# Half of the expert weights requested by GpSimd instead of SyncE in a hybrid layer with 32 experts

## The chip, the cores and the metric

The kernel runs on one core of one Trainium2 chip. The metric is the time of one execution on the device, in microseconds (us). The kernel before was run three times: 1280.94 us in the median, from 1280.16 to 1281.85 us. One further execution was profiled; all rows below come from it.

A core has TensorE (PE in the profile; PEld is its weight load), VectorE (DVE), ScalarE (ACT), GpSimd (POOL) and SyncE (SP). Transfers between HBM and the on-chip memory are done by 16 DMA engines, which take requests from queues. SyncE computes nothing here: it waits for semaphores and requests transfers.

## The reference

The layer first mixes tokens in three ways, and then applies a mixture of experts. Only the second part is touched by the change:

```
x = x + merged @ w_out
h = rmsnorm(x, ffn_norm_g)
logits = h @ w_router + b_router            # 256 tokens, 32 experts
top_vals, top_idx = top_k(logits, 4)
comb = weights of the 4 chosen experts, softmax over them
for e in range(32):
    hid = h @ w1[e] + b1[e]                 # w1[e]: 1024 x 2048 float32, 8 MB
    act = clamped SwiGLU of hid
    y   = act @ w2[e] + b2[e]               # w2[e]: 1024 x 1024 float32, 4 MB
    out = out + comb[:, e] * y
x = x + out
```

All is float32. The reference multiplies every token by every expert; the kernel gathers for each expert the tokens that chose it. The weights of all 32 experts are read once from HBM: 32 x 12 MB.

## The kernel before

**Stages.** The first part (three mixers and the output projection) takes up to about 350 us of the span. Then comes the mixture of experts (function `moe`, first pass), which lasts almost to the end. Experts are handled in pairs. For each expert, the up to 64 gathered tokens (`SLOTS`) are multiplied with w1 (`first_matrix`, matmuls on line 1303, bias on line 1315), VectorE and ScalarE compute the activation, TensorE transposes it (line 1323), multiplies with w2 (`second_matrix`, line 1338), and a scatter (`scatter`, line 1354) adds the result to the accumulators of all tokens. Gathers (line 1277) and transposes of slots (line 1382) lie between. If an expert has more than 64 tokens, further passes under a register condition read weights again; they are not part of what is discussed here.

**Units and the ring.** Expert weights come in 192 units of 2 MB: four units for a w1, two for a w2. They are numbered in the order in which TensorE uses them: w1 of expert 0, w1 of expert 1, w2 of expert 0, and from then on w1 of expert e+1 (4 units) and w2 of expert e (2 units) in turn, ending in w2 of experts 30 and 31. Unit 190 and unit 191, the last two, are w2 of expert 31. A w1 unit puts 16 KB into each of the 128 partitions in one run; a w2 unit puts two runs of 8 KB into each.

A ring of ten places (`UNITS = 10`) holds them: unit u lies in place u % 10. Units 0 to 9 are requested during the first part. From unit 10 on (the ring's second turn), unit u is requested once TensorE has finished unit u - 10. Two semaphores tell that: `used` counts finished units, all but the second w2 unit of an expert, whose end is counted by `y_full`. The TensorE side waits in `arrived` (line 1281) for the semaphore of the place, `landed[u % UNITS]`, which each landed transfer raises by 16.

**Who requests.** Before the change, one loop of SyncE (lines 467 to 474) waits and requests each of units 10 to 191 in order, by `feed`. All transfers of the weights are thus in one queue. GpSimd's program ends with `gained(1, 1)` (line 620), ahead of the experts. The queue of GpSimd carries no transfer at all before the change. The program reserves room in the on-chip memory for descriptors of transfers that a program writes itself, as a GpSimd request needs: `dynamic_dma_scratch_size=512` on line 1931.

The functions that the diff touches:

Of the kernel before, what the change touches and what calls it, by code (L numbers as in the profile page):

```python
# [27 lines left out]
P = 128  # L28
# [13 lines left out]
EXPERTS, TOPK = 32, 4  # L42
SLOTS = 64
UNITS = 10
W1_UNITS, W2_UNITS = 4, 2
# [61 lines left out]
FEED = [(1, 0), (1, 1), (2, 0)] + [f for e in range(1, EXPERTS - 1) for f in ((1, e + 1), (2, e))] + [(2, EXPERTS - 1)]  # L107
FIRST_UNIT = {}
for _m, _e in FEED:
    FIRST_UNIT[_m, _e] = sum(W1_UNITS if _f == 1 else W2_UNITS for _f, _ in FEED[:FEED.index((_m, _e))])  # L110
TOTAL_UNITS = EXPERTS * (W1_UNITS + W2_UNITS)


def hybrid_layer(nc, x, mem, positions, attn_norm_g, mem_norm_g, w_in, b_gate,
# [6 lines left out]
    with ctx:  # L121
# [3 lines left out]
        def sem(name):  # L125
            return ctx.enter_context(nc.semaphore(name))
# [7 lines left out]
        units = [arena[:, kb * KB:(kb + 16) * KB] for kb in UNIT_AT]  # L134
# [164 lines left out]
        out_ready, out_done = sem("out_ready"), sem("out_done")  # L299

        landed = [sem(f"landed{s}") for s in range(UNITS)]
        used = sem("used")
        again = [sem(f"again{s}") for s in range(W1_UNITS + W2_UNITS)]
        w1_again_used, w2_again_used = sem("w1_again_used"), sem("w2_again_used")
        y_full = sem("y_full")
# [19 lines left out]
        def wait_emptied(eng, name):  # L325

            eng.wait_ge(bank_free[BANK[name]], TURN[name])
# [2 lines left out]
        acc = [[ps[:, 2 * t + n, :] for n in range(2)] for t in range(TT)]  # L330
        H0, YB, TB = 4, 6, 7


        @block.sync
        def _(sp):
# [91 lines left out]
            sp.dma_start(wr_sb, w_router.rearrange("(k p) n -> p k n", p=P)).then_inc(wr_in, 16)  # L427
            load_block(17)

            w1v = w_mlp1.rearrange("e (j p i) n -> e j p (i n)", p=P, i=2)  # L430
            w2v = w_mlp2.rearrange("e (u q p i) n -> e u p q (i n)", p=P, q=2, i=2)

            def weights(m, e, j):
                return w1v[e, j] if m == 1 else w2v[e, j]

            def shaped(m, unit):
                return unit if m == 1 else unit.rearrange("p (q n) -> p q n", q=2)

            def feed(u):
                m, e = [f for f in FEED if FIRST_UNIT[f] <= u][-1]  # L440
                sp.dma_start(shaped(m, units[u % UNITS]), weights(m, e, u - FIRST_UNIT[m, e]))\
                    .then_inc(landed[u % UNITS], 16)
# [22 lines left out]
            wait_full(sp, "logit1")  # L465
            sp.dma_start(b2_sb[0:EXPERTS, :], b_mlp2).then_inc(b2_in, 16)
            for u in range(UNITS, TOTAL_UNITS):
                m, e = [f for f in FEED if FIRST_UNIT[f] <= u - UNITS][-1]
                if (m, u - UNITS - FIRST_UNIT[m, e]) == (2, W2_UNITS - 1):
                    sp.wait_ge(y_full, e + 1)  # L470
                else:
                    sp.wait_ge(used, u - UNITS + 1 - sum(1 for x in range(EXPERTS)
                                                         if FIRST_UNIT[2, x] + W2_UNITS <= u - UNITS))
                feed(u)

            sp.wait_ge(count_ready, 1)
            most = sp.value_load(count[0:1, 0:1], min_val=0, max_val=SEQ)
            with sp.Fori(1, PASSES) as p:
                with sp.If(most > p * SLOTS):
                    sp.wait_ge(y_full, p * EXPERTS)  # L480
                    before = (p - 1) * EXPERTS

                    def first_again(e, wait=True):
                        for j in range(W1_UNITS):
                            if wait:
                                sp.wait_ge(w1_again_used, (before + e) * W1_UNITS + (j + 1 - W1_UNITS))
                            sp.dma_start(units[j], w1v[e, j]).then_inc(again[j], 16)

                    def second_again(e, wait=True):
                        for j in range(W2_UNITS):  # L490
                            if wait and j == 0:
                                sp.wait_ge(w2_again_used, before + e)
                            elif wait:
                                sp.wait_ge(y_full, p * EXPERTS + e)
                            sp.dma_start(shaped(2, units[W1_UNITS + j]), w2v[e, j]).then_inc(again[W1_UNITS + j], 16)

                    first_again(0, wait=False)
                    first_again(1)
                    second_again(0, wait=False)
                    with sp.Fori(1, EXPERTS - 1) as e:  # L500
                        first_again(e + 1)
                        second_again(e)
                    second_again(EXPERTS - 1)
# [9 lines left out]
        def _(pool):  # L513
            steps = [0]

            def link(ins):

                steps[0] += 1
                ins.then_inc(pool_step, 1)
                pool.wait_ge(pool_step, steps[0])  # L520
# [25 lines left out]
            for i in range(ROPE_HALF):  # L546
                f = float(np.float32(ROPE_THETA ** (-i / ROPE_HALF)))
# [53 lines left out]
            def gained(t, n):  # L601

                wait_emptied(pool, f"o{t}{n}")
                pool.tensor_tensor(h2[:, t, 512 * n:512 * n + 512].rearrange("p (j i q) -> p j i q", j=2, i=2),
                                   xres[:, t, 512 * n:512 * n + 512].rearrange("p (j q i) -> p j i q", j=2, i=2),
                                   g_ffn[:, 512 * n:512 * n + 512].rearrange("p (j q i) -> p j i q", j=2, i=2),
                                   ALU.mult).then_inc(h2_ready, 1)
# [3 lines left out]
            for t in range(TT):  # L611
                first, second = ss[:, 2 * t:2 * t + 1], ss[:, 2 * t + 1:2 * t + 2]
                if t == 1:
                    gained(1, 0)
                pool.wait_ge(sq_done, 5 + 2 * t)
                link(pool.tensor_scalar(first, first, 1.0 / D, NORM_EPS, ALU.mult, ALU.add))
                pool.wait_ge(sq_done, 6 + 2 * t)
                link(pool.tensor_scalar(first, second, 1.0 / D, first, ALU.mult, ALU.add))
                pool.tensor_tensor(first, first, half[:, 0:1], ALU.pow).then_inc(rstd_done, 1)
                gained(t, 1)  # L620


        @block.scalar
# [281 lines left out]
        def _(pe):  # L905
# [96 lines left out]
            for r in range(4):  # L1002
                for i, (ab, ca) in enumerate(((ab_re, ca_re), (ab_im, ca_im))):
                    for j in range(4):
                        for h in range(2):
                            s, q = slice(STATE * h, STATE * h + STATE), 4 * r + j
# [274 lines left out]
            def arrived(m, e, j):  # L1281

                u = FIRST_UNIT[m, e] + j
                pe.wait_ge(landed[u % UNITS], 16 * (u // UNITS + 1))
                return units[u % UNITS]

            def first_matrix(eg, par, wait_hid, between, expert=None):
# [5 lines left out]
                for k in range(KD):  # L1293
                    if k % 2 == 0 and expert is None:
                        pe.wait_ge(again[k // 2], (eg + (par + 1 - EXPERTS)) * 16)
                        unit = units[k // 2]
                    elif k % 2 == 0:
                        unit = arrived(1, expert, k // 2)
                    w = unit[:, (k % 2) * 2048:(k % 2) * 2048 + 2048]
                    for n in range(2):  # L1300
                        for h in range(2):
                            q = 2 * n + h
                            ins = mm(ps[SLOTS * h:SLOTS * h + SLOTS, H0 + n, :],  # L1303
                                     hgT[:, k, SLOTS * par:SLOTS * par + SLOTS], w[:, 512 * q:512 * q + 512],
                                     start=(k == 0), stop=False, skip_group_check=True)
                    if k % 2 == 1:
                        ins.then_inc(w1_again_used if expert is None else used, 1)
                    if k in between:
                        between[k]()
# [137 lines left out]
        def _(dve):  # L1447
# [198 lines left out]
            for n in range(2):  # L1646
                for t in range(TT):
                    wait_emptied(dve, f"q{n}{t}")
            heads8 = [(t, q_tm[:, t, 512 * n:512 * n + 512].rearrange("p (h d) -> p h d", h=8))
                      for n in range(2) for t in range(TT)]  # L1650
            r_of = [sums(v, 8, HD) for _, v in heads8]
            for t in range(TT):
                wait_emptied(dve, f"kv{t}")
# [287 lines left out]
```

## Time and profile before

| what | before |
|---|---|
| three runs, median (lowest to highest) | 1280.94 us (1280.16 to 1281.85) |
| profiled execution, its time | 1281.63 us |
| its span, first to last instruction | 1279.9 us |
| TensorE busy | 1221.8 us, 95% |
| VectorE, ScalarE, GpSimd busy | 280.8, 206.9, 92.2 us |
| moved by DMA | 452.90 MB |
| queue of SyncE (q1), share of 16 engines | 86.5% |

The span is 1.73 us shorter than the execution's time; the rest lies outside the first and last instruction. "Busy" of TensorE counts matmuls with modelled ends, so that a full line is not TensorE at its peak. "DMA share" is the mean busy share of the 16 DMA engines, which can come out a little above 1. The chain that ended last is followed back from the last instruction; a wait in it is put down to what released it. The time from issue to landing of a transfer includes the time that it stands in its queue.

### The profile page before, as it was taken

What the parts mean: (1) busy time and instruction counts of PE and PEld (TensorE: products, weight loads), DVE (VectorE), ACT (ScalarE), POOL (GpSimd) and SP (SyncE); (2) the same over time, 40 slices, a digit from 0 to 9 for tenths busy, and PEclk for the clock granted to TensorE, in tenths of its full rate; (3) what the DMA queues carried; (4) which work ended last, traced back from release to release, by engine and by line L of the source; (5) the groups of instructions that cost most, each with busy time, mean ns of one, the idle gap of its engine ahead of it and who ended that gap; (6) DMA issues with size and microseconds to landing.
All of it is one profiled execution on the core that took longest, in us unless ns stands there. A gap on an engine that the chain in (4) does not pass through costs nothing.

```text
span 1279.9 us, 14739 instructions
## 1 busy us (share of the span) xinstructions
PE 1221.8 (95%) x6153; PEld 561.0 (44%) x6153; DVE 280.8 (22%) x692; ACT 206.9 (16%) x420; POOL 92.2 (7%) x189
## 2 busy tenths in 40 slices
PE   8999999999999999999999999898999989898986
PEld 4447888887533333333333333333332323233321
DVE  4876126313211021010210101020110101010101
ACT  2215447500211001011010101000010101010100
POOL 1294800000200000000000000000000000000000
PEclk9999999999999999999999999999999999999999
DMA  9732428176889999999999999999999999999994
GB/s 309 253 132 81 155 43 311 68 278 215 328 351 405 415 428 426 426 425 426 426 425 425 424 425 425 425 426 426 427 426 426 426 426 425 425 424 425 426 424 173
DMA packets 71208, 452.90 MB, mean 354 GB/s; under 512 B 15286, under 2 KB 17416, under 8 KB 38376
## 3 DMA queue, kind: packets, MB, share of 16 engines
q1 hardware_dynamic: 70960, 451.92, 86.5%
q8 instruction: 51, 0.84, 0.3%
q14 instruction: 13, 0.11, 0.0%
q10 hardware_dynamic: 184, 0.04, 0.0%
HBM read 448.66 MB, written 1.05 MB: 351 GB/s over the span
## 4 chain that ended last, share of the span: by engine, by line
PE 60%; DMA 33%; SPq 2%; DVE 1%; ACT 1%; issue 1%; POOL 1%; PEldq 0%; ACTq 0%; DVEq 0%; PEld 0%; POOLq 0%
DMA arena<-in_w_mlp 33%; PE ps L1303 22%; PE ps L1101 10%; PE ps L1338 7%; PE ps L942 6%; PE ps L1277 3%; PE ps L1354 3%; PE ps L1184 2%; SPq L410 2%; PE ps L970 1%; PE ps L1315 1%; PE ps L1323 1%; PE ps L927 1%; PE ps L1382 1%; PE ps L1088 0%
## 5 line engine op out<-in xcount | busy, mean ns | idle before, releaser
L1303 PE MATMUL ps<-arena 128*64 128x512 f32 x2048 | 471.3, 600 | 25.1 <-DMA arena<-in_w_mlp 23.7
L1303 PEld LDWEIGHTS ps<-arena 128*64 128x64 f32 x2048 | 137.9, 137 | 305.6 <-issue 267.3
L1338 PE MATMUL ps<-arena 128*64 128x512 f32 x1024 | 232.5, 598 | 14.5 <-DMA arena<-in_w_mlp 14.5
L1861 DVE TENSOR_SCALAR arena<-ps 128x512 f32<-128x512 f32 x32 | 22.1, 692 | 764.7 <-PE ps L1315 764.7
L1101 PE MATMUL ps<-arena 128*128 128x256 f32 x704 | 155.4, 380 | 0.6 <-ACT arena L738 0.5
L1101 PEld LDWEIGHTS ps<-arena 128*128 128x128 f32 x704 | 132.6, 190 | 21.2 <-issue 3.7
L1338 PEld LDWEIGHTS ps<-arena 128*64 128x64 f32 x1024 | 70.2, 136 | 163.0 <-issue 141.5
L942 PE MATMUL ps<-arena 128*128 128x512 f32 x192 | 82.9, 592 | 0.0
L1277 PEld LDWEIGHTS ps<-arena 128*128 128x128 f32 x480 | 55.8, 191 | 24.3 <-issue 24.3
L1354 PE MATMUL ps<-sq,arena 64*128 64x512 f32 x256 | 63.6, 615 | 0.7 <-ACT sq L849 0.7
L1277 PE MATMUL ps<-arena 128*128 128x128 f32 x480 | 61.6, 281 | 0.0
L841 ACT COPY arena<-ps 128x512 f32<-128x512 f32 x32 | 18.8, 586 | 231.7 <-PE ps L1323 231.7
L942 PEld LDWEIGHTS ps<-arena 128*128 128x128 f32 x192 | 36.3, 190 | 45.0 <-issue 45.0
L849 ACT COPY sq<-ps 128x512 f32<-128x512 f32 x32 | 18.8, 586 | 169.1 <-PE ps L1338 169.1
L845 ACT ACTIVATE arena<-arena 128x512 f32<-128x512 f32 x32 | 20.2, 631 | 150.3 <-DVE arena L1861 150.3
L1354 PEld LDWEIGHTS ps<-sq,arena 64*128 64x128 f32 x256 | 22.0, 186 | 41.8 <-issue 40.2
L859 ACT COPY arena<-ps 128x512 f32<-128x512 f32 x16 | 9.4, 586 | 172.3 <-PE ps L1382 172.3
L836 ACT COPY arena<-ps 128x512 f32<-128x512 f32 x32 | 18.8, 586 | 110.7 <-PE ps L1277 105.2
L1315 PE MATMUL ps<-arena 32*64 32x512 f32 x256 | 34.8, 613 | 0.0
L1184 PE MATMUL ps<-arena 128*128 128x512 f32 x64 | 28.1, 593 | 0.0
L638 ACT COPY arena<-ps 128x512 f32<-128x512 f32 (+2 forms) x44 | 21.8, 557 | 23.3 <-PE ps L927 10.2
L1323 PEld LDWEIGHTS ps<-ident,arena 128*128 128x128 f32 x128 | 13.4, 140 | 26.0 <-issue 26.0
(222 smaller groups left out, 692.6 us busy)
## 6 DMA issues: line engine op xcount, KB each, us to landing
arena<-in_w_mlp SPq DMA_DIRECT2D x192, 2048.0 KB, 40.3
arena<-in_w_in SPq DMA_DIRECT2D x10, 2048.0 KB, 8.5
arena<-in_w_mem_kv SPq DMA_DIRECT2D x2, 2048.0 KB, 9.6
arena<-in_w_br_swa SPq DMA_DIRECT2D x2, 2048.0 KB, 12.3
arena<-in_w_out SPq DMA_DIRECT2D x2, 2048.0 KB, 8.6
arena<-in_w_in SPq DMA_DIRECT2D x4, 512.0 KB, 7.2
arena<-in_w_br_ssm SPq DMA_DIRECT2D x1, 2048.0 KB, 7.6
arena<-in_w_br_mem SPq DMA_DIRECT2D x1, 2048.0 KB, 8.3
```

The lines of the kernel that those rows point to most:

```text
L410: sp.dma_start(toep[GCH * t:GCH * t + GCH, j, :, :, GCH * t:P], lag[32 * j:32 * j + GCH, :, :, 0:w]).then_inc(toep_in, 16)
L638: nc.scalar.copy(dst, src).then_inc(bank_free[BANK[name]], 1)
L942: ins = mm(o, lhs[:, k, P * t:P * t + P], w[:, k, :], start=(k == 0), stop=(k == KD - 1))
L1101: ins = mm(o[:, SEQ * c:SEQ * c + SEQ], w[:, k, P * ch:P * ch + P], rhs[:, k, :], start=(k == 0), stop=(k == kn - 1), skip_group_check=True)
L1184: ins = mm(o, merged[:, k, P * t:P * t + P], w[:, k, :], start=(k == 0), stop=(k == KD - 1))
L1277: ins = mm(ps[:, b, P * k:P * k + P], h2[:, t, P * (4 * n + k):P * (4 * n + k) + P], onehot[:, t, :], start=(t == 0), stop=(t == TT - 1), ...
L1303: ins = mm(ps[SLOTS * h:SLOTS * h + SLOTS, H0 + n, :], hgT[:, k, SLOTS * par:SLOTS * par + SLOTS], w[:, 512 * q:512 * q + 512], start=(k = ...
L1315: ins = mm(ps[SLOTS * h:SLOTS * h + SLOTS, H0 + n, :], bias_row[rows, par, :], b1_sb[rows, :], start=False, stop=True, skip_group_check=True)
L1323: ins = nc.tensor.transpose(ps[:, TB, P * (2 * n + j):P * (2 * n + j) + P], act_sb[:, par, n, P * j:P * j + P], ident[:, :])
L1338: ins = mm(ps[SLOTS * o:SLOTS * o + SLOTS, b, :], src[:, 2 * (q // 2) + i, SLOTS * (q % 2):SLOTS * (q % 2) + SLOTS], w[:, 512 * o:512 * o ...
L1354: mm(acc[t][h], scT[SLOTS * h:SLOTS * h + SLOTS, par, P * t:P * t + P], y_sb[SLOTS * h:SLOTS * h + SLOTS, :], start=False, stop=False, ski ...
L1861: V.tensor_scalar(hid_g, h[:, :, :, 0], LIMIT, None, ALU.min).then_inc(glu_in, 1)
```

## The change

The loop over units 10 to 191 is split by parity. SyncE keeps the even units. GpSimd requests the odd units from 11 on, 91 of them, at the end of its own program and on its own queue. The wait for a place that is given back is the same for both (`wait_given_back`). The odd units of the second turn and later raise semaphores of their own, `landed_odd`, since a semaphore must not be raised from two queues; `arrived` waits for these. Units 0 to 9 are requested as before.

```diff
+        landed_odd = [sem(f"landed_odd{s}") for s in range(UNITS // 2)]
...
+        def wait_given_back(eng, u):
+
+            m, e = [f for f in FEED if FIRST_UNIT[f] <= u][-1]
+            if (m, u - FIRST_UNIT[m, e]) == (2, W2_UNITS - 1):
+                eng.wait_ge(y_full, e + 1)
+            else:
+                eng.wait_ge(used, u + 1 - sum(1 for x in range(EXPERTS) if FIRST_UNIT[2, x] + W2_UNITS <= u))
...
             for u in range(UNITS, TOTAL_UNITS):
-                m, e = [f for f in FEED if FIRST_UNIT[f] <= u - UNITS][-1]
-                if (m, u - UNITS - FIRST_UNIT[m, e]) == (2, W2_UNITS - 1):
-                    sp.wait_ge(y_full, e + 1)
-                else:
-                    sp.wait_ge(used, u - UNITS + 1 - sum(1 for x in range(EXPERTS)
-                                                         if FIRST_UNIT[2, x] + W2_UNITS <= u - UNITS))
-                feed(u)
+                if u % 2 == 0:
+                    wait_given_back(sp, u - UNITS)
+                    feed(u)
...
                 gained(t, 1)
+
+            for u in range(UNITS + 1, TOTAL_UNITS, 2):
+                m, e = [f for f in FEED if FIRST_UNIT[f] <= u][-1]
+                wait_given_back(pool, u - UNITS)
+                pool.dma_start(shaped(m, units[u % UNITS]), weights(m, e, u - FIRST_UNIT[m, e]))\
+                    .then_inc(landed_odd[u % UNITS // 2], 16)
...
                 u = FIRST_UNIT[m, e] + j
-                pe.wait_ge(landed[u % UNITS], 16 * (u // UNITS + 1))
+                if u > UNITS and u % 2:
+                    pe.wait_ge(landed_odd[u % UNITS // 2], 16 * (u // UNITS))
+                else:
+                    pe.wait_ge(landed[u % UNITS], 16 * (u // UNITS + 1))
```

`weights`, `shaped` and the views of the weights move out of SyncE's function unchanged.

SyncE's requests within the experts, before (the names in_w_mlp stand for the weights of both matrices; 128x4096 is a w1 unit, 128x2x2048 a w2 unit):

```order
64 L441 DMA arena<-in_w_mlp 128x4096 [waits y_full]
65 L441 DMA arena<-in_w_mlp 128x2x2048 [waits used] x2
66 L441 DMA arena<-in_w_mlp 128x4096 [waits used] x3
67 L441 DMA arena<-in_w_mlp 128x4096 [waits y_full]
68 L441 DMA arena<-in_w_mlp 128x2x2048 [waits used] x2
```

The same stretch of SyncE after the change:

```order
63 L450 DMA arena<-in_w_mlp 128x4096 [waits used] x2
64 L450 DMA arena<-in_w_mlp 128x2x2048 [waits used]
65 L450 DMA arena<-in_w_mlp 128x4096 [waits used] x2
66 L450 DMA arena<-in_w_mlp 128x2x2048 [waits used]
67 L450 DMA arena<-in_w_mlp 128x4096 [waits used] x2
```

Of each group of six requests, three are left, and none of them waits for `y_full` any more: the places of second w2 units are all odd.

GpSimd's program ended so before:

```order
182 L618 TENSOR_SCALAR ss<-ss 128x1 [waits sq_done,pool_step]
183 L619 TENSOR_TENSOR ss<-ss,half 128x1 [waits pool_step]
184 L604 TENSOR_TENSOR arena<-xres,arena 128x512 [waits bank_free0]
185 L121 UNCONDITIONAL_BRANCH
```

And now, behind the same last computing instruction (line 604 is now 609):

```order
184 L609 TENSOR_TENSOR arena<-xres,arena 128x512 [waits bank_free0]
185 L630 DMA arena<-in_w_mlp 128x4096 [waits used] x2
186 L630 DMA arena<-in_w_mlp 128x2x2048 [waits used]
187 L630 DMA arena<-in_w_mlp 128x4096 [waits used]
188 L630 DMA arena<-in_w_mlp 128x4096 [waits y_full]
189 L630 DMA arena<-in_w_mlp 128x2x2048 [waits used]
```

The 91 odd requests stand behind everything else that GpSimd does. Both queues carry the same pattern, two w1 units and one w2 unit in turn. On the other engines no instruction moves.

## Rows read from the trace of the kernel before

**Rows 1.** Page: busy times; the DMA share in 40 slices of the span.

```profile
PE 1221.8 (95%) x6153; PEld 561.0 (44%) x6153; DVE 280.8 (22%) x692; ACT 206.9 (16%) x420; POOL 92.2 (7%) x189
...
DMA  9732428176889999999999999999999999999994
```

**Rows 2.** Windows of 100 us: length, busy times, PEclk, DMA share, GB/s.

```profile
630.00:730.00 100.00, 100.00 (x500) 36.96 (x502) 15.12 (x36) 10.73 (x18) 0.00 (x0) 1.00 1.01 426
730.00:830.00 100.00, 93.75 (x456) 33.46 (x454) 10.23 (x22) 8.34 (x14) 0.00 (x0) 1.00 1.01 425
1130.00:1230.00 100.00, 92.71 (x452) 32.58 (x450) 14.14 (x32) 8.97 (x15) 0.00 (x0) 1.00 1.01 426
```

**Rows 3.** Waits of PE, 715 to 1264 us: us in total, times, longest.

```profile
PE ps L1303 <- DMA arena<-in_w_mlp: 23.7, 21, 1.8
PE ps L1338 <- DMA arena<-in_w_mlp: 14.5, 18, 1.2
```

**Rows 4.** Chain of waits, 460 to 590 us: start, us, what.

```profile
474.45 7.02 PE ps L1338 x32
...
528.60 7.02 PE ps L1338 x32
```

**Rows 5.** Queue q1 on the page; line 441 from 700 us on.

```profile
q1 hardware_dynamic: 70960, 451.92, 86.5%
...
L441 SPq DMA_DIRECT2D arena<-in_w_mlp x106: 378/4246/9119, 701.5 to 1222.8; - x106
...
DMA to landing us min/median/max: 38.6/42.0/46.1
```

**Rows 6.** Timeline around the first requests of the second turn.

```profile
346.15 1.50 POOL L604 TENSOR_TENSOR arena<-xres,arena 128x512 f32<-128x512 f32 x1
...
355.84 0.34 SPq L441 DMA_DIRECT2D arena<-in_w_mlp x1
359.28 0.33 SPq L441 DMA_DIRECT2D arena<-in_w_mlp x1
```

**Rows 7.** GpSimd's longest kind of instruction, by line: busy us, mean ns.

```profile
L573 POOL TENSOR_TENSOR arena<-arena 128x2048 f32<-128x2048 f32 x2 | 9.4, 4710 | 0.2
```

**Rows 8.** Timeline of PE at the end: start, us, what, idle before.

```profile
1223.48 3.65 PE L1338 MATMUL ps<-arena 128*64 128x512 f32 x16 [1.21 <-DMA arena<-in_w_mlp]
1228.46 3.65 PE L1303 MATMUL ps<-arena 128*64 128x512 f32 x16 [1.33 <-DMA arena<-in_w_mlp]
1233.27 1.94 PE L1303 MATMUL ps<-arena 128*64 128x512 f32 x8 [1.16 <-DMA arena<-in_w_mlp]
...
1253.01 1.08 PE L1338 MATMUL ps<-arena 128*64 128x512 f32 x4 [0.94 <-DMA arena<-in_w_mlp]
...
1258.05 3.65 PE L1338 MATMUL ps<-arena 128*64 128x512 f32 x16 [0.65 <-DMA arena<-in_w_mlp]
1261.63 1.99 PE L1354 MATMUL ps<-sq,arena 64*128 64x512 f32 x8
1263.55 3.65 PE L1338 MATMUL ps<-arena 128*64 128x512 f32 x16
```

**Rows 9.** Windows of 5 us near the end, columns as in rows 2.

```profile
1130.00:1135.00 5.00, 5.00 (x29) 1.61 (x26) 3.08 (x8) 0.63 (x1) 0.00 (x0) 1.00 1.02 433
1145.00:1150.00 5.00, 5.00 (x24) 1.59 (x22) 0.00 (x0) 0.00 (x0) 0.00 (x0) 1.00 0.99 418
1220.00:1225.00 5.00, 3.79 (x20) 1.25 (x18) 1.07 (x2) 0.00 (x0) 0.00 (x0) 1.00 1.03 436
1235.00:1240.00 5.00, 5.00 (x26) 1.80 (x26) 0.00 (x0) 0.39 (x1) 0.00 (x0) 1.00 0.99 415
1255.00:1260.00 5.00, 4.35 (x22) 1.49 (x20) 0.00 (x0) 0.88 (x2) 0.00 (x0) 1.00 0.58 239
1260.00:1265.00 5.00, 5.00 (x24) 1.63 (x22) 0.00 (x0) 0.00 (x0) 0.00 (x0) 1.00 0.13 56
```

More of the change, by code:

```diff
@@ L331, in hybrid_layer, with weights, shaped @@
         H0, YB, TB = 4, 6, 7
+        w1v = w_mlp1.rearrange("e (j p i) n -> e j p (i n)", p=P, i=2)
+        w2v = w_mlp2.rearrange("e (u q p i) n -> e u p q (i n)", p=P, q=2, i=2)
+        def weights(m, e, j):
+            return w1v[e, j] if m == 1 else w2v[e, j]
+        def shaped(m, unit):
+            return unit if m == 1 else unit.rearrange("p (q n) -> p q n", q=2)
+        def wait_given_back(eng, u):
[4 more added lines that the diff above has]
+                eng.wait_ge(used, u + 1 - sum(1 for x in range(EXPERTS) if FIRST_UNIT[2, x] + W2_UNITS <= u))
         @block.sync
@@ L428, in _ @@
             load_block(17)
[L430 to L437, printed above, removed]
             def feed(u):
```

## The prediction

> **What bounds the kernel now.** I read the page first. TensorE is busy for 95% of the span, which looks like the bound, but the slices of the DMA share stand at 9 from the fifteenth to the last but one [rows 1]. Two resources are full at once, so I went to the windows. From 630 to 730 us TensorE is busy for all of 100 us and the DMA moves 426 GB/s. From 730 us on the DMA still moves 425 to 426 GB/s, but TensorE falls to 93.75 and 92.71 us of 100 [rows 2]. The waits say why: between 715 and 1264 us TensorE waits 21 and 18 times for weights, 38.2 us in all, never longer than 1.8 us [rows 3].
>
> The two rates show how this comes about. While nothing holds TensorE, a pair of experts, that is twelve units, takes from 474.45 to 528.60, 54.15 us or 4.51 us for a unit [rows 4]. The DMA needs 2048 KB (2,097,152 bytes) at 425.5 GB/s, the middle of 425 and 426, which is 4.93 us for a unit, 59.1 us for twelve. TensorE is the faster one: it uses up the lead of the ring and from about 715 us on runs at the pace of the transfers. As the DMA is full all the while, the end is set by the moment at which the last unit lands, plus what TensorE does from there. How early a unit is requested sets nothing: a request lands 42.0 us after its issue, 38.6 at least [rows 5], so 42.0 / 4.93 = 8.5 units stand in the queue at a time.
>
> At the end, the load runs out. Unit 190 is waited for and starts at 1258.05; its matmuls run 3.65 us, the scatter starts at 1261.63, and unit 191 follows the scatter without a wait at 1263.55 [rows 8]. In the last two windows the DMA moves 239 and then 56 GB/s; a share of 0.13 is two of sixteen engines [rows 9]. I take the landing of unit 190 as T - 5.0 = 1257.9 and that of unit 191 as T = 1262.9, one unit's time later.
>
> **The change part by part.** *SyncE loses 91 of 182 requests.* It waits for places most of the time, and each request stands 8.5 units deep in the queue [rows 5]. Worth 0.
>
> *GpSimd gains 91 requests and their waits.* Nothing stands behind them on GpSimd. Its last instruction of before starts at 346.15 and takes 1.50 us; the first odd place is given back at 359.28, when SyncE requests unit 11 [rows 6]. The start is not late. What GpSimd needs for one request isn't in the trace. Bounds: 0.33 us, as SyncE's [rows 6], and 4.71 us, the longest kind of instruction that GpSimd runs [rows 7]. One request is due every 2 x 4.93 = 9.86 us, so even the upper bound hides behind the transfers queued ahead, as long as an odd unit is still in flight meanwhile. I take 0.
>
> *TensorE's waits.* As many as before, on other semaphores. Worth 0.
>
> *The rate of the DMA.* Same bytes, same 16 engines, from about 360 us to 1257.9, some 898 us. At an equal rate it is 0, and this is what I take, since the engines are busy to a share of 1.01 already [rows 2]: there is no idle time that a second queue could fill. But the trace has no stretch with two busy queues. Bounds: the best and the worst 5 us of the late windows, 436 and 415 GB/s [rows 9]: 898 x (425.5 / 436 - 1) = -21.6 us, and 898 x (425.5 / 415 - 1) = +22.7 us.
>
> *The order of landing.* This is the term that I expect to see. In one queue unit 190 has all engines until it is in, then unit 191. With two queues the two are in flight together. The sum of bytes is the same, so the last one lands at T as before, but unit 190 lands d later, with d from 0 (its queue leads by a unit or more) to 5.0 us (both end together). Before the change the stretch from 1258.05 to the end has no slack: unit 190, scatter, unit 191, one behind the other [rows 8]. So d goes into the time whole. In the middle of the run the same shift costs nothing, since TensorE only waits differently for a stream that is full. The requests begin half a pair apart, 355.84 and 359.28 [rows 6], with equal patterns in both queues; if they keep half a unit's lead, unit 191 has half of its bytes left when unit 190 is in, and d is 2.5 us. I take 2.5.
>
> *Sum:* 0 + 0 + 0 + 0 + 2.5 against the profiled execution's 1281.63 us (span 1279.9 and 1.73 around it): 1284.1 us. The median of the three runs is 0.7 us lower, so 1283.4 by that; I say 1284.
>
> **The rivals.** *A parity lags (slower by much more).* If the engines don't serve the queues alike, or GpSimd's requests come late, one parity falls back until the ring's ten places stop the other, some four units of lead. The stream stays full, but at the end the other parity is all in, and the last units of the lagging one land 4.93 us apart while each brings two units of TensorE's work, 2 x 4.51 = 9.02 us. TensorE is then the bound. Worked out from rows 8, say with odd units late: TensorE starts unit 185 at 1233.27 and ends unit 191's matmuls at 1267.2 (1263.55 + 3.65); less the waits of 0.94 and 0.65 on the way, this is 32.3 us of work. Unit 185 would land three units before T, at T - 14.8, so the end comes at T + 17.5, where it was at T + 4.3: +13.2 us, 1294.8. Counted from unit 183, it starts at 1223.48, 9.8 us earlier, of which 2.5 are waits: 39.6 - 19.7 = 19.9, so +15.6. If only unit 187 and later lag, 32.3 - 9.0 - 9.9 = 13.4, so +9.1. For it: nothing in the trace says that two queues share alike, and the program reserves only 512 bytes per partition for GpSimd's descriptors, which may hold few units at a time. Against: both queues hold transfers of the same sizes in the same order.
>
> The Trainium skill's page "DMA: Bandwidth & Descriptors" says under "Queues, rings and completion order" that each DMA engine goes round its queues by packets, and that a packet is typically some 9 to 17 descriptors. If GpSimd's packets held a whole share of a unit and SyncE's single runs, the odd units would lead and the even ones be the lagging parity, with the price just given; no run here shows packets of either kind side by side yet.
>
> *The stream slows.* Something that GpSimd's queue brings (descriptors fetched from memory, an engine that gets more to do) makes one engine slower, and every unit waits for the slowest. Between 0 and +22.7 us; half way, +11.3, 1293. For it: two of sixteen engines are already behind at the end [rows 9], so there is no reserve. Against: nothing in the trace.
>
> The same page, under "Latency and other measured facts", holds DMA engines 7 and 15 to be usually slower than the others and guesses that this belongs to GpSimd's way of making descriptors; by that rule this rival would be the result.
>
> *The stream quickens (the other side).* The place is the 16 DMA engines between 360 and 1258 us: with a packet of a second queue at hand, an engine starts it while the last one is being closed, and the small gaps between packets and between units go. Between 0 and -21.6 us; half way -10.8, 1270.8. It decides in favour of faster from a rate 0.3% above 425.5 GB/s on, where it outweighs the 2.5 us of the order. For it: 5 us windows reach 433 and 436 GB/s [rows 9], so 426 is not the ceiling at every moment. Against: the share is at 1.01, and windows of 418 and 415 stand beside these [rows 9].
>
> *The change does nothing.* The units land in their old order (d near 0): 1281.6.
>
> **How the numbers follow.** About 0.2%, 2.6 us, is what a measurement of this kernel can tell from no change. Forecast (equal rate, d from 0 to 5): 0.48, its own range 1281 to 1287; of this 0.25 lie within 0.2% (d below 2.6, the rival of no effect among them) and 0.23 above. A parity lags: 0.20. The stream slows: 0.13, nearly all of it above 0.2%. The stream quickens: 0.19, of which 0.18 is below -0.2%. In all: faster 0.18, same 0.26, slower 0.56. The range goes from 1270, which leaves out the better half of the quickened stream (0.09), to 1299, which leaves out the worse half of the slowed one and the tail of the lagging parity (0.09).
>
> **What would show it.** In the changed profile GpSimd's queue should carry about 91 x 2.1 = 191 MB and SyncE's queue 261 MB; the windows from 430 us on should stay at 425 to 426 GB/s. At the end, unit 190 should start up to 5 us later than T - 5, unit 191 right behind its scatter. If TensorE's waits for weights fall mostly on one parity, and the last 20 us show TensorE busy without a wait after the DMA has run dry, a parity lagged. If the windows show 420 or 430 GB/s, the rate decides and the forecast is wrong. A GpSimd request of over 9.86 us would break the step that costs it at nothing.

## The result, and the profile after

The changed kernel took 1285.52 us in the median of 7 runs (1282.85 to 1287.23), against 1281.3 us (1280.16 to 1281.93) for the kernel before: a ratio of 1.0031 with a 95% interval from 1.002 to 1.0043. It is slower by some 4 us. The profiled execution was the fastest of the seven, 1282.85 us with a span of 1281.1 us; that has to be kept in mind below.

The queues on the page of the changed kernel: packets, MB, share of 16 engines (before [rows 5]: one queue with 451.92 MB).

```profile
q1 hardware_dynamic: 53888, 261.07, 51.0%
q0 software_dynamic: 17072, 190.85, 35.4%
```

The bytes are split as forecast. The windows of the changed kernel, to be laid beside [rows 2]:

```profile
630.00:730.00 100.00, 100.00 (x502) 36.65 (x500) 15.13 (x36) 10.72 (x18) 5.93 (x10) 1.00 1.01 425
730.00:830.00 100.00, 92.60 (x439) 32.05 (x435) 10.24 (x22) 7.74 (x13) 6.66 (x11) 0.98 1.01 425
1130.00:1230.00 100.00, 97.26 (x470) 34.17 (x470) 14.14 (x32) 9.55 (x16) 5.91 (x10) 0.98 1.01 426
```

The stream is untouched: 425 to 426 GB/s, share 1.01. New is the granted clock of TensorE, 0.98 where it was 1.00: between 730 and 1230 us it falls six times to its lower level (1.2 of 2.4 GHz), for 3.4 us each, as in the window from 755 to 770 us, 0.89, where TensorE had just waited 2.37 us for a unit. The requests, from the views of lines 450 (SyncE) and 630 (GpSimd): durations in ns, who waited for these units, and the times to landing.

```profile
L450 SPq DMA_DIRECT2D arena<-in_w_mlp x100: 327/328/509, 256.6 to 1218.9; - x100
...
  PE ps L1352: 2.8, 4
  PE ps L1317: 0.5, 1
...
DMA to landing us min/median/max: 7.3/39.1/48.4
```

```profile
L630 POOL DMA_DIRECT2D arena<-in_w_mlp x91: 528/556/787, 358.8 to 1255.2; - x91
...
  issue: 697.7, 74
...
  PEld ps L1317: 33.7, 13
  PE ps L1317: 22.8, 10
...
DMA to landing us min/median/max: 8.4/19.4/22.1
```

A request costs GpSimd 0.53 to 0.79 us. TensorE's matmuls waited 3.3 us for SyncE's units and 27.5 us (22.8 and 4.7) for GpSimd's. That is 30.8 us, less than the 38.2 us before the change, but in 23 waits where it was 39, so each is longer. GpSimd waits 74 times for something that no engine's instruction releases ("issue"), and its units land 19.4 us after issue, two units' time of a queue that gets half of the stream, against 39.1 us for SyncE's.

The end of the changed kernel, TensorE's timeline, to be laid beside [rows 8] (line 1317 is 1303 of before, 1352 is 1338, 1368 is 1354), and GpSimd's last request:

```profile
1230.72 3.65 PE L1317 MATMUL ps<-arena 128*64 128x512 f32 x16
1237.12 1.94 PE L1317 MATMUL ps<-arena 128*64 128x512 f32 x8 [2.75 <-DMA arena<-in_w_mlp]
...
1252.13 4.51 PE L1352 MATMUL ps<-arena 128*64 128x512 f32 x20
1256.57 0.66 PE L1337 MATMUL ps<-ident,arena 128*128 128x128 f32 x4
1257.16 6.23 PE L1352 MATMUL ps<-arena 128*64 128x512 f32 x28
1263.32 1.99 PE L1368 MATMUL ps<-sq,arena 64*128 64x512 f32 x8
1265.24 3.65 PE L1352 MATMUL ps<-arena 128*64 128x512 f32 x16
```

```profile
1255.20 0.73 POOL L630 DMA_DIRECT2D arena<-in_w_mlp  x1 [17.12 <-issue]
```

This is not the end that I forecast. Unit 190 is not waited for at all. The last wait of TensorE for weights is for unit 185, at 1237.12, where it was at 1233.27 [rows 8]; from there TensorE works without a gap to 1268.89. Unit 185 is 3.85 us late. Before, 1.59 us of waits lay between it and the end, and 0.6 us more goes with them here; so the matmuls of unit 191 end 1.7 us later (1268.89 against 1267.2), and the span grows by 1.2.

When the units land (issue plus time to landing, in us) shows more than TensorE's waits do:

| unit | 182 | 183 | 184 | 185 | 186 | 187 | 188 | 189 | 190 | 191 |
|---|---|---|---|---|---|---|---|---|---|---|
| before | 1218.5 | 1223.4 | 1228.3 | 1233.2 | 1238.1 | 1243.0 | 1248.0 | 1253.0 | 1257.9 | 1262.8 |
| changed | 1222.3 | 1226.9 | 1230.6 | 1237.1 | 1240.4 | 1245.0 | 1251.8 | 1254.9 | 1258.3 | 1264.4 |
| later by | 3.8 | 3.5 | 2.3 | 3.8 | 2.2 | 2.0 | 3.8 | 1.9 | 0.4 | 1.6 |

Units of both queues land late, and not the odd ones alone. It is so all along: of units 60 to 181 the even ones land 3.0 us later than before in the mean, the odd ones 3.2 us. This fits two units in flight together, each of which is in later than if it had all engines for itself. TensorE waits for unit 185 because that one lands 6.5 us after unit 184, where it was 4.9 us. Unit 190 is hardly late: GpSimd asks for unit 191 only at 1255.20, so from 1255 to 1257 us GpSimd's queue moves nothing beside unit 190, and TensorE comes to it some 1.6 us after it has landed.

### The profile page after: what moved, and what is told of

Its sections match the earlier page's. It is cut to its first block, busy times and chain, and to the rows that moved or that the text cites. A ratio compares the mean times of both kernels' runs of the same rounds, so it can differ in the third digit from the quotient of the medians.

```text
span 1281.1 us, 14739 instructions
## 1 busy us (share of the span) xinstructions
PE 1230.0 (96%) x6153; PEld 562.6 (44%) x6153; DVE 280.7 (22%) x692; ACT 206.7 (16%) x420; POOL 147.1 (11%) x280
## 3 DMA queue, kind: packets, MB, share of 16 engines
q1 hardware_dynamic: 53888, 261.07, 51.0%
q0 software_dynamic: 17072, 190.85, 35.4%
## 4 chain that ended last, share of the span: by engine, by line
PE 76%; DMA 17%; issue 2%; SPq 1%; DVE 1%; ACT 1%; POOL 1%; PEldq 0%; ACTq 0%; DVEq 0%; PEld 0%; POOLq 0%
PE ps L1317 28%; DMA arena<-in_w_mlp 17%; PE ps L1352 12%; PE ps L1112 10%; PE ps L953 6%; PE ps L1368 5%; PE ps L1288 4%; PE ps L1195 2%; PE ps L1329 2%; SPq L428 1%; PE ps L981 1%; PE ps L1337 1%; PE ps L938 1%; PE ps L1396 1%; PE ps L1099 0%
## 5 line engine op out<-in xcount | busy, mean ns | idle before, releaser
L1317 PE MATMUL ps<-arena 128*64 128x512 f32 x2048 | 478.8, 609 | 25.4 <-DMA arena<-in_w_mlp 23.3
L1352 PE MATMUL ps<-arena 128*64 128x512 f32 x1024 | 232.3, 598 | 7.6 <-DMA arena<-in_w_mlp 7.5
L630 POOL DMA_DIRECT2D arena<-in_w_mlp x91 | 54.9, 604 | 854.1 <-issue 697.7
L1368 PEld LDWEIGHTS ps<-sq,arena 64*128 64x128 f32 x256 | 22.8, 192 | 46.9 <-issue 45.4
## 6 DMA issues: line engine op xcount, KB each, us to landing
arena<-in_w_mlp SPq DMA_DIRECT2D x101, 2048.0 KB, 39.1
arena<-in_w_mlp POOLq DMA_DIRECT2D x91, 2048.0 KB, 19.4
```

Source lines behind the costliest of these rows:

```text
L630: pool.dma_start(shaped(m, units[u % UNITS]), weights(m, e, u - FIRST_UNIT[m, e]))\
L1317: ins = mm(ps[SLOTS * h:SLOTS * h + SLOTS, H0 + n, :], hgT[:, k, SLOTS * par:SLOTS * par + SLOTS], w[:, 512 * q:512 * q + 512], start=(k = ...
L1352: ins = mm(ps[SLOTS * o:SLOTS * o + SLOTS, b, :], src[:, 2 * (q // 2) + i, SLOTS * (q % 2):SLOTS * (q % 2) + SLOTS], w[:, 512 * o:512 * o ...
L1368: mm(acc[t][h], scT[SLOTS * h:SLOTS * h + SLOTS, par, P * t:P * t + P], y_sb[SLOTS * h:SLOTS * h + SLOTS, :], start=False, stop=False, ski ...
```

## The experiments

All twelve were timed over several rounds beside the kernel before. Its medians beside the three groups were 1281.63, 1281.99 and 1281.16 us. The three with unit 191, units 185 to 191 or units 182 to 191 given to SyncE differ in one number, X:

```diff
-                if u % 2 == 0:
+                if u % 2 == 0 or u >= X:
                     wait_given_back(sp, u - UNITS)
                     feed(u)
...
-            for u in range(UNITS + 1, TOTAL_UNITS, 2):
+            for u in range(UNITS + 1, X, 2):
```

with semaphores of their own for SyncE's odd units.

### Unit 191 alone back to SyncE (X = 191)

> Unit 191 alone goes back to SyncE's queue, behind unit 190; GpSimd keeps the odd units up to 189. Theory A (the end): in the changed kernel's trace GpSimd issues unit 191 only at 1255.20, after a wait of 17.1 us, and the DMA share falls to 0.64 and 0.85 in the two windows from 1250 to 1260 us, so some 2.5 us of transfer are lost at the end. With unit 191 queued early the hole goes: 1281.5 to 1283, 2 to 4 us under the changed kernel. Theory B (the waits in pairs make TensorE's clock fall 8 times for 3.4 us on the way, and TensorE is late for that): no change from the changed kernel, 1284 to 1286.

1284.46 us (1282.34 to 1287.3, 11 runs), ratio 1.0024, interval 1.0015 to 1.0033. The hole went. Windows of this kernel from 1245 us on:

```profile
1245.00:1250.00 5.00, 5.00 (x28) 1.74 (x26) 0.00 (x0) 0.59 (x1) 0.00 (x0) 1.00 1.01 419
1250.00:1255.00 5.00, 5.00 (x29) 1.38 (x27) 2.67 (x4) 0.63 (x1) 0.00 (x0) 1.00 0.95 395
1255.00:1260.00 5.00, 5.00 (x26) 1.76 (x24) 0.00 (x0) 0.77 (x2) 0.00 (x0) 1.00 0.52 216
```

The time hardly followed: it is 1.1 us less, which the spread of the runs doesn't tell from nothing, and most of the price is still there. So the request held back for 17.1 us is real, but TensorE, which works without a gap through these windows, does not wait for it. Theory A in this form falls.

### The last ten, then the last seven units back to SyncE (X = 182; X = 185)

> SyncE requests all of the last ten units, 182 to 191, in order; GpSimd the odd ones from 11 to 181. Theory A: the end is that of the kernel before, 1281 to 1282, and TensorE takes unit 190 some 5 us ahead of unit 191. Theory B: 1284 to 1286, since the alternation up to unit 181 is untouched.

> 512 bytes; SyncE requests units 185 to 191 in order, GpSimd the odd ones up to 183. In the changed kernel's trace TensorE's last wait for weights is for unit 185 (1237.12, where the kernel before starts it at 1233.27), and 31.8 us of its work follow without any wait. Theory E (the end is set by the landing of unit 185 and the work behind it): with unit 185 in SyncE's queue, right behind unit 184, it lands early and the time is 1281 to 1282. Theory H (what counts are the last two units or the held back request): 1284 to 1286 is excluded for it by the run with unit 191 alone only in part, so it says 1283 to 1285 here. In both the alternation up to unit 183 is untouched.

X = 182: 1280.84 us (11 runs), ratio 0.9994 (0.9985 to 1.0003). X = 185: 1281.19 us (11 runs), ratio 0.9998 (0.9989 to 1.0007). Both are the kernel before. TensorE at the end of the second:

```profile
1230.64 5.32 PE L1320 MATMUL ps<-arena 128*64 128x512 f32 x24
...
1253.23 1.08 PE L1355 MATMUL ps<-arena 128*64 128x512 f32 x4 [0.54 <-DMA arena<-in_w_mlp]
...
1258.27 3.65 PE L1355 MATMUL ps<-arena 128*64 128x512 f32 x16 [0.65 <-DMA arena<-in_w_mlp]
```

The first row is units 184 and 185 in one go; the waits are back at units 189 and 190, where they are in [rows 8]. The alternation from unit 11 to 183, with all its waits for pairs and falls of the clock, costs nothing. In the trace of X = 185 unit 185 lands at 1233.5, where it was 1233.2 before the change and 1237.1 after it. The price lies in who requests units 185 to 189 (unit 191 alone gave 1.1 us, within the spread). Theory E holds, theory H and the clock on the way (theory B) fall.

### Alternation in the last ten units only

> 512 bytes; SyncE requests everything up to unit 182 in order and the even units behind it; GpSimd only units 183, 185, 187, 189 and 191. If all of the change's price lies in the last ten units, this costs what the whole change costs: 1284 to 1286. If a part of it comes from the 800 us before (clock, stream), less: 1282 to 1283.5. TensorE's clock should be full up to about 1200 us in both.

```diff
-                if u % 2 == 0:
+                if u % 2 == 0 or u < 183:
...
-            for u in range(UNITS + 1, TOTAL_UNITS, 2):
+            for u in range(183, TOTAL_UNITS, 2):
```

1295.61 us (4 runs), ratio 1.0106 (1.0091 to 1.0122). I had expected 1286 at most. TensorE's timeline, and GpSimd's first request:

```profile
1204.13 5.18 PE L1352 MATMUL ps<-arena 128*64 128x512 f32 x16 [4.90 <-DMA arena<-in_w_mlp]
...
1223.72 3.14 PE L1317 MATMUL ps<-arena 128*64 128x512 f32 x8 [4.06 <-DMA arena<-in_w_mlp]
...
1238.64 8.43 PE L1352 MATMUL ps<-arena 128*64 128x512 f32 x32 [3.16 <-DMA arena<-in_w_mlp]
```

```profile
1180.63 0.95 POOL L630 DMA_DIRECT2D arena<-in_w_mlp  x1 [834.39 <-PE ps L1317]
```

GpSimd's queue is empty when it asks for unit 183 at 1180.63, while SyncE's queue is some eight units deep. The new request overtakes them all (unit 183 lands at 1197.6, unit 182 at 1238.5) and takes its part of the stream from units that TensorE needs first. The units asked for first come late: waits of 4.90, 4.06 and 3.16 us, and unit 182 starts at 1238.64, which starts at 1218.62 in the kernel before. From 1238.64 TensorE has no wait for weights any more. This is the rival of a lagging side, with SyncE's units as the side that lags: +14.4 us measured. The +13.2 worked out ahead of the result was for odd units, counted from unit 185, so that the two are so close is partly chance.

### More room for GpSimd's descriptors

> The changed kernel with 896 bytes per partition for descriptors in place of 512, no other edit. If the reserved room is what holds GpSimd's requests back (74 of its waits end with nothing that the profile shows, and its units land 19.4 us after issue against 39.1 for SyncE's), the time to landing of GpSimd's units grows to 30 us or more, unit 191 is issued before 1245 and the hole at 1250 goes. Theory A then says 1282 to 1285: no hole, but units 190 and 191 may land together, which costs up to 5 us. If the room isn't it, landing stays at 19.4 us and the time at 1285.

> The changed kernel with 768 bytes. Under Q one more unit of GpSimd is in flight than with 512, one fewer at times than with 896: landing of its units at some 28 to 38 us, windows between 425.5 and 430, 1276 to 1283. Under P the shift is 256 bytes, not 384: if the gain needs the address not to lie on some larger step, it may be absent here, 1284.

> The changed kernel with its 512 bytes, and an unused tensor of 384 bytes per partition ahead of the data, so that all addresses are those of the kernel with 896 bytes while the room for GpSimd's requests is the old one. Theory P: windows of 429 to 430 GB/s and 1276 to 1278. Theory Q: 425.5 GB/s and 1285, as the changed kernel.

| kernel | reserved, bytes | data moved by, bytes | landing of GpSimd's units, us | GB/s, 730 to 830 us | time, us | ratio (interval) |
|---|---|---|---|---|---|---|
| changed | 512 | 0 | 19.4 | 425 | 1285.52 | 1.0031 (1.002 to 1.0043) |
| 768 bytes | 768 | 256 | 30.7 | 425 | 1285.55 | 1.0033 (1.002 to 1.0045) |
| 896 bytes | 896 | 384 | 38.7 | 429 | 1275.83 | 0.9956 (0.9943 to 0.997) |
| 512 bytes and unused tensor | 512 | 384 | 19.1 | 429 | 1276.49 | 0.9956 (0.9942 to 0.997) |

Two things fall apart cleanly. The room decides how many units of GpSimd are in flight (landing 19.4, 30.7, 38.7 us after issue), and that is worth nothing here: 768 bytes gives the time of 512, and 512 with the shift gives the time of 896. The place of the data decides the rate: 425 or 429 GB/s. Theory P holds for 384 bytes, theory Q falls. I had put the first of the three kernels at 1282 to 1285; it ran at 1275.83, since the place of the data was not among my reasons.

The profile of the kernel with 768 bytes is of its slowest run, 1287.65 us, and shows what the fastest run of the changed kernel hides. Its timeline of TensorE at unit 185:

```profile
1239.26 3.68 PE L1317 MATMUL ps<-arena 128*64 128x512 f32 x8 [4.18 <-DMA arena<-in_w_mlp]
1242.87 2.75 PE L1368 MATMUL ps<-sq,arena 64*128 64x512 f32 x8
```

Two windows of the same kernel, at this place:

```profile
1235.00:1240.00 5.00, 0.82 (x4) 0.29 (x4) 0.00 (x0) 0.00 (x0) 0.48 (x1) 0.76 1.00 421
1240.00:1245.00 5.00, 5.00 (x14) 1.50 (x12) 0.00 (x0) 0.00 (x0) 0.24 (x1) 0.56 1.00 419
```

Unit 185 comes 6.0 us later than in the kernel before and after an idle time of 4.18 us. The clock then stands at its lower level (0.76 and 0.56 over these windows, of 1.2 and 2.4 GHz), and eight matmuls take 3.68 us where they take 1.94, the scatter 2.75 where it takes 1.99. That is 2.5 us more, with no slack behind it. The changed kernel's profile has no fall at this place. Those of the kernels with unit 191 by SyncE and with 896 bytes have one: the first eight matmuls of unit 185 take 3.52 and 3.49 us, 1.6 more than 1.94. So has the one with the unused tensor: 2.82 us, and 2.75 for the scatter, together 1.6 more.

### The place of the data alone

> The kernel before (all units by SyncE) with 896 bytes reserved in place of 512; nothing uses them, but all tensors lie 384 bytes further on in each partition. The changed kernel with 896 bytes ran at 1275.83 us with windows of 428 to 430 GB/s. Theory P (the place of the data: transfers into shifted addresses are faster): windows of 429 to 430 GB/s here too, 898 x (425.5/429.5 - 1) = -8.4 us, so 1273. Theory Q (two well filled queues make the stream faster): windows of 425.5 GB/s and 1281 to 1282.

> The kernel before with 640 bytes reserved: all tensors 128 bytes further on than with 512. With 896 (384 bytes further) the stream ran at 429 GB/s and 1273.5 us, with 768 (256 further) at 425. If what counts is that addresses are no multiples of 256 bytes, this runs like 896: 1273 to 1274.5. If it is the 384 bytes as such, another time between 1273 and 1283.

The kernel before with 896 bytes reserved: 1273.49 us (5 runs), ratio 0.9938 (0.9924 to 0.9951). With 640: 1273.71 us, ratio 0.9943 (0.9929 to 0.9957). One of the windows of the first, beside [rows 2]:

```profile
730.00:830.00 100.00, 97.61 (x480) 34.60 (x478) 10.38 (x23) 8.92 (x15) 0.00 (x0) 1.00 1.01 429
```

So a change of one number in the kernel before, with no second queue, is worth 8 us. In the kernel the big tensor starts at byte 640 of its partition (512 reserved, 128 of constants). Moved by 128 or 384 bytes it starts at 768 or 1024, which are multiples of 256, and the stream runs at 429 GB/s; at 640, or moved by 256 to 896, which are not, it runs at 425. The expectation for 640 bytes had this the wrong way round: it called the shifted addresses no multiples of 256, and they are the multiples.

The Trainium skill, page "DMA: Bandwidth & Descriptors", section "How a descriptor splits into AXI transactions", says that the first transaction of a descriptor which does not start on a 256-byte boundary starts at the boundary below it, and that the bytes ahead of the start are fetched without use. That is told of what is read; here it is the destination that was moved. The runs agree in sign, 425 against 429 GB/s, and show no transactions, so the cause behind the boundary is not shown.

### Both put together

> 896 bytes and the last ten units all by SyncE in order. If the end costs some 4 us wherever two queues are in flight together (1285.52 against 1280.84 with 512 bytes), this runs at 1275.8 - 4 = 1272, 0.7% below the kernel before. If the end's price belonged to the small room, it stays at 1275 to 1276.

1273.51 us (5 runs), ratio 0.9935 (0.9922 to 0.9949). The price of two queues at the end, 1275.83 - 1273.51 = 2.3 us, goes when SyncE takes the last ten units, as it did without the shift, though it was less than the 4 us that I had put down; what is left is the kernel before with the shift, 1273.49. A second queue has no gain of its own.

### All units by GpSimd

> GpSimd requests all units from 10 to 191 in order on its own queue, room of 512 bytes as in the changed kernel: one queue, but GpSimd's. If two units in flight are enough, the windows stay at 425 GB/s and the time at 1281 to 1283 plus the hole at the end (unit 191 waits for unit 189 or 190 to land: up to 5 us more). If GpSimd's queue itself is slower, the windows show it: at 415 GB/s the time would be 1304. If the queue runs dry between two w2 units (each needs more room than a w1 unit), one gap of about 2 us for each of 31 experts: 1281 + 62 = 1343.

> All units from 10 on by GpSimd, 896 bytes. With 512 bytes this ran at 1414.5 us and 370 GB/s, with an issue waiting for room. If the small room was the reason, the stream is full here: 428 to 430 GB/s and, in one queue, in order, 1273 to 1277, as the kernel before with 896 bytes (1273.5). If GpSimd's queue as such is slower, well above: 1300 or more.

With 512 bytes 1414.52 us, ratio 1.1047 (1.1032 to 1.1062); with 896 bytes (and the shift) 1273.19 us, ratio 0.9935 (0.9921 to 0.9948). The same window of the two, 512 first:

```profile
730.00:830.00 100.00, 84.39 (x380) 29.36 (x378) 7.56 (x18) 7.64 (x13) 10.72 (x18) 0.93 0.89 370
```

```profile
730.00:830.00 100.00, 96.30 (x468) 34.36 (x466) 10.24 (x22) 8.92 (x15) 12.45 (x22) 1.00 1.01 429
```

Here the room decides, as the place of the data is worth only 4 of the 59 GB/s between the two: the share of the DMA is 0.89 with 512 bytes, where a unit lands 11.0 us after its issue in the median, and 1.01 with 896, where it is 19.2 us. That the one queue runs dry while the next request waits for room is how I read this. All that I had put down, 1281 to 1283, 1304 and 1343 with gaps, was too low. With 896 bytes GpSimd's queue feeds the 16 engines as well as SyncE's does: 1273.19 against 1273.49. Nothing in it points to a slow queue. In the changed kernel, with 512 bytes too, the share is 1.01: SyncE's queue leaves no gap open.

## Why the prediction was right or wrong, point by point

- **The bound** (the stream of weights from 430 us on, TensorE at its pace from 715 us): right. Every run that moved the rate moved the time, 425.5 to 429 GB/s being 898 x (425.5 / 429 - 1) = -7.3 us by the prediction's own formula against some -8 measured.
- **SyncE's and GpSimd's requests at nothing:** right; 0.60 us in the mean each, within the bounds, and up to unit 183 without effect. That GpSimd's requests are held back by the room I had as an argument for a lagging side; it happens 74 times, and the time is the same with 768 bytes, where it happens 37 times.
- **The rate at 0:** right for the change, which leaves 425 to 426 GB/s. The rivals of a slower and a faster stream did not come. The guess of slower engines with GpSimd's descriptors, in the Trainium skill's page "DMA: Bandwidth & Descriptors", section "Latency and other measured facts", would have made this rival the result. The stream as a whole does not bear it out: all units by GpSimd with room enough run at 429 GB/s, as by SyncE; single engines were not looked at.
- **The order of landing, +2.5 us:** this is the step that failed, in its place and its size. Its mechanism is borne out, units of two queues in flight together and each in later by 0 to 5 us: units 182 to 189 are 1.9 to 3.8 us late. But I had let it enter the time at unit 190 alone, which was 0.4 us late and is not waited for, and had left the last landing at T, where unit 191 is 1.6 us late. What sets the end is unit 185, late by 3.85 us in the fastest run and by 6.0 in a slow one of the kernel with 768 bytes. TensorE has 31.8 us of work behind it with no wait, more than the six transfers that are left take (6 x 4.93 = 29.6 us). The prediction used this sum, but only for the rival "a parity lags", with a parity some four units behind. Here no parity is behind: unit 185 is late by about a unit's time. By that sum, 32.3 us of work behind unit 185 against the end at 1267.2, the delay of 3.85 less 1.59 of waits gives +2.3, and +1.7 was measured.
- **The number:** 1284 against 1285.52 is near by luck. The +2.5 was worked out for a unit that costs nothing, and of the two things that cost something, one was priced only in a rival and the other not at all.
- **The sign named for a lagging parity** (waits on one parity, the last 20 us without a wait) came true without its cause: 27.5 of 30.8 us of waits are for odd units and the last 31.8 us have none, yet both parities land late alike. It takes the landings to tell the two apart.
- **The rest of the 4.2 us** I put down to the clock, which the prediction left out, and to how late unit 185 is from run to run (2.0 us in the profile with unit 191 by SyncE, 6.0 in that with 768 bytes). Waits for pairs are longer (2.8 us, against 1.8 at most), the clock falls after some of them, and a fall at unit 185 costs up to 2.5 us. Five profiles bear on it: no fall there in the changed kernel's fastest run (1282.85), one in each of the four others. That it makes the median 4.2 us slower where the profiled run is 1.2 us slower is argued from these, not shown run by run.
- **The middle of the run costs nothing:** right, shown by X = 185.
- **Packets of GpSimd that favour it:** from the rule of the Trainium skill's page "DMA: Bandwidth & Descriptors", section "Queues, rings and completion order", that an engine goes round its queues by packets, I had made even units that come late. The trace shows no such thing: both parities land late alike (3.0 and 3.2 us). The profile's packets do not differ either: GpSimd's 91 units have 17072, just as many as SyncE's queue has fewer (70960 - 53888).

What stays open: why some units land 2 us later and others 4, in both queues, so that unit 185 comes 6.5 us behind unit 184. The small room is not what makes unit 185 late: TensorE starts it at 1239.26 with 768 bytes, and with 896 bytes at 1228.46, where the kernel before with 896 bytes starts it at 1224.88. With 896 bytes the odd units do land somewhat later than the even ones, 2.3 against 1.3 us in the mean behind the kernel before with 896 bytes; what makes them do so is not shown.

## What to carry to other kernels

Where one stream of large transfers is full, a second queue adds nothing but changes the order of landing; that is free in the middle and is paid at the end, from the last unit behind which the consumer has more work than the stream has transfers left. Split so only as long as the end is still far, and never let an empty queue overtake a deep one. Before moving requests about, look where the destination starts in its partition: here 128 bytes were worth twice what the whole change cost.

## What the runs showed of the hardware

- Two queues in flight together move what one does: 425 to 426 GB/s, share 1.01.
- With every other unit of 2 MB on a second queue, each unit lands later than in a single queue, by 3.0 us (even) and 3.2 us (odd) in the mean.
- A new request on an empty queue gets its part of the stream at once, past some eight units queued elsewhere: +14.4 us for five requests of 2 MB.
- GpSimd's descriptors need room: with 512 bytes per partition one queue of 2 MB transfers reaches 370 GB/s, with 896 it reaches 429.
- Destinations in the on-chip memory that start on a multiple of 256 bytes (768, 1024): 429 GB/s; 128 bytes beside it (640, 896): 425.
- After an idle time of 4.18 us TensorE's matmuls ran at its lower clock (3.68 against 1.94 us for eight, granted clock 0.56 in that window).
